# GpSimd computes 20 convolution taps of channel block 3 beside mixer A instead of 7 of block 0 beside mixer B; VectorE's taps, the splitting of the mixer B heads and two of their loads are rescheduled

## The chip, the cores and the metric

One core of one Trainium2 chip runs the whole program. The metric is device time in microseconds (us). Three runs of the kernel before gave 1787.27, 1788.92 and 1789.12 us, median 1788.92 us. A difference of about 0.2% (3.6 us) is what a measurement of this kernel can tell from no change.

## The reference, cut to what matters

Two layers of a decoder trunk, 512 tokens, model width 1024. Each layer mixes tokens in three branches, gates them, merges them, and is followed by a SwiGLU feed-forward stage.

```python
y_a = dsa_attention(qa, ka, va, qi, ki, wi)          # mixer A: 8 query heads, one shared k/v head, top-128 keys
y_b = causal_attention(q_full, k_full, v_b)          # mixer B: 8 heads of 96 (64 + 32 rotary), values of 64
# mixer C: GLU -> causal depthwise convolution of width 31 over 512 channels -> LayerNorm -> swish
h = a * sigmoid(g)
h = conv_general_dilated(h, conv_w, ..., feature_group_count=C_CH) + conv_b
y_c = silu(layer_norm(h, ln_g, ln_b))
gates  = sigmoid(gate_pre + b_gate)                  # three groups of 1024 columns
merged = gates[0] * (y_a @ w_branch[0]) + gates[1] * (y_b @ w_branch[1]) + gates[2] * (y_c @ w_branch[2])
```

## The kernel before, in words

Every product is float32 held as a high part (rounded to the PE's float32 type) and a low part (the rest), and takes three matmuls: high by high, high by low, low by high (`three`, L1231 to L1233). Weights arrive as tiles of 128 x 1024. Tile t goes from memory into `wraw[t % 2]` (SP's queue, `load`, L592), ScalarE (ACT) writes its high part `wh[t % 4]` (`high`, L806), GpSimd (POOL) writes its low part `wl[t % 4]` (`low`, L661). SP may load tile t only when the low part of tile t-2 is finished (`lo_ready`), since the raw buffer is then free.

**The attention stage** of a layer runs the 64 units (head, block of 128 queries) of both mixers in slots, one unit to a slot: slots 0 to 31 are mixer B (8 heads of 4 units), slots 32 to 63 mixer A. Between them PE does the gate projections: 24 weight tiles, T_GATE (T for short) to T+23, cut in "parts" of three matmuls, some 2.7 parts to a slot, so that a tile takes about three slots. In slot n PE computes the scores of unit n, turns (transposes) the probabilities of unit n-2, and, in slot 4h+6, multiplies the values of head h. The path of a unit is: PE score, VectorE (DVE) `mask` (L1752), ACT exponential (L844), DVE `inverse` (L1759), ACT `probabilities` (L851), PE turn (L1356), ACT high part `pt_h` (L860), DVE low part `pt_l` (L1767), PE `value` (L1400, waits for the low parts of the head's four units). The order of each engine is written out by hand: `attention_steps` makes one list for PE and ACT, DVE has its own loop over slots, POOL goes by weight tiles (t = T+n+3 is reached when ACT splits that tile, in the slot in which PE starts tile n).

**The heads of mixer B.** SP loads head h's queries and keys into `q_raw`/`k_raw[h % 2]` (`load_head`, L615 to L617) at a place in its queue given by `HEAD_AT` (behind the load of a certain weight tile), and not before the scores of head h-2 are finished (`head_free`: unit 4h-5). ACT makes the high parts: queries (`head_queries`, L815) ahead of the turned probabilities of a slot, keys (L820) and values (`head_values`, L824) after them, in the slot given by `PREP`: slot 4h-3. POOL makes the low parts (`HEAD_LOW_AT`, L702, L704) and those of the values (`V_LOW_AT`, L711).

**The convolution** of mixer C is 4 channel blocks of 31 taps. Of block 0, POOL does taps 0 to 6 (`POOL_TAPS`), one each beside tiles T+3 to T+9, into `th_conv`; a tap there is a product (L683) and an addition (L685). DVE does the other 117 taps as one instruction each (L1792), accumulating in a PSUM bank, one or two to a slot (`TAPS_AT`), blocks in the order 1, 0, 2, 3. It takes over POOL's sum with L1785. DVE also does the last quarter of mixer A's key selection in slots 2 to 13 (L1728, L1730), two steps a slot. POOL adds the finished blocks up for the mean (`CONV_ADD_AT`, L692), and DVE needs `keep_bias` (POOL, L718) from slot 33 on. The embeddings `praw` are loaded by ACT at the layer's start (L983) and are used only after the branches (L1072).

Layer 0's attention lies at 163 to 368 us of the span, layer 1's at 1049 to 1253 us.

Of the kernel before, what the change touches and what calls it, by code (L numbers as in the profile page):

```python
# [19 lines left out]
ALU = mybir.AluOpType  # L20
# [5 lines left out]
P = 128  # L26
# [94 lines left out]
PREP = {4 * h - 3: ("B", h) for h in range(2, BH)}  # L121
# [12 lines left out]
POOL_TAPS = 7  # L134
POOL_TAPS_AT = {T_GATE + LEAD + n: range(n, n + 1) for n in range(POOL_TAPS)}
# [4 lines left out]
V_LOW_AT = {T_GATE + LEAD + n: h for h, n in enumerate((0, 2, 3, 5, 6, 7, 9, 10))}  # L140
KA_LOW_AT = T_GATE + LEAD + 7
CONV_ORDER = (1, 0, 2, 3)
TAPS = [(j, k) for j in CONV_ORDER for k in range(POOL_TAPS if j == 0 else 0, CW)]
TAPS_AT, _taps = [], 0
for _slot in range(UNITS):
    _n = 1 if _slot <= KEEP_SLOT and _slot % 4 != 1 else 2
    TAPS_AT.append(TAPS[_taps:_taps + _n])
    _taps += _n
assert _taps == len(TAPS)

CONV_ADD_AT = {1: T_GATE + 17, 2: T_GATE + 21, 3: T_BR + 2}
# [62 lines left out]
def head_free(h):  # L214
# [4 lines left out]
HEAD_AT = {T_GATE + 2: (0, 1), T_GATE + 6: (2,), T_GATE + 8: (3,), T_GATE + 9: (4,), T_GATE + 10: (5,),  # L219
           T_GATE + 12: (6,), T_GATE + 13: (7,)}  # L220
# [104 lines left out]
V_FRONT, V_ATTN, V_CONV, V_LN1, V_LN2 = 127 - len(SELECT_LATE), 115 + len(SELECT_LATE), 5, 22, 22  # L325
# [29 lines left out]
def build(nc, x_t, ple_t, pos, freq, weights, params, out):  # L355
    with ExitStack() as ctx:
# [287 lines left out]
        def _(pool):  # L644
# [29 lines left out]
            def tap(layer, k):  # L674

                product, acc, h, w = th_conv[:, 0], th_conv[:, 1], hconv[:, 0, k:k + S], column("cw", k)
                at = layer * (POOL_TAPS - 1) + k
                if k == 0:
                    pool.wait_ge(conv_in, layer * CK + CK)
                    nc.gpsimd.tensor_scalar(acc, h, w, column("cb", 0), ALU.mult, ALU.add).then_inc(tapped, 1)  # L680
                    return
                pool.wait_ge(tapped, layer * POOL_TAPS + k)
                nc.gpsimd.tensor_scalar(product, h, w, None, ALU.mult).then_inc(product_ready, 1)  # L683
                pool.wait_ge(product_ready, at)
                nc.gpsimd.tensor_tensor(acc, acc, product, ALU.add).then_inc(tapped, 1)  # L685
# [8 lines left out]
            for layer in range(L):  # L694
# [3 lines left out]
                for t in range(T_GATE, T_OUT):  # L698
# [7 lines left out]
                    for k in POOL_TAPS_AT.get(t, ()):  # L706
                        tap(layer, k)
                    if t in V_LOW_AT:
                        n = V_LOW_AT[t]
                        pool.wait_ge(v_high, layer * BH + (n + 1))  # L710
                        nc.gpsimd.tensor_tensor(ukv_r[:, :, n * P + BN:n * P + P], ukv[:, :, n * P + BN:n * P + P],  # L711
                                                ukv_r[:, :, n * P:n * P + BN].bitcast(F32),
                                                ALU.subtract).then_inc(v_low, 1)
# [6 lines left out]
                    if t == KA_LOW_AT:  # L720
# [6 lines left out]
                                                ALU.subtract).then_inc(va_low, 1)  # L727
                    for j in range(1, CK):
# [63 lines left out]
        def _(act):  # L792
# [34 lines left out]
            def attention(layer, first):  # L827
# [42 lines left out]
                for kind, n in STEPS:  # L870
                    if kind == "part" and n[1] == 0:
                        high(T_GATE + n[0] + LEAD, first)
                    elif kind == "part" and n[1] == DK - 1:
                        g, j = GATE_ORDER[n[0]]
                        if (g, j) == (2, 2):
                            act.wait_ge(acc_taken, layer + 1)
# [75 lines left out]
            for layer in range(L):  # L952
                first = layer * TILES
                for kind, n in FRONT:
# [10 lines left out]
                    if kind == "heads":  # L965
# [3 lines left out]
                        for h in range(2):  # L969
                            head_values(layer, h)  # L970
                        continue
                    if kind == "tile":
                        if layer == 0 or n > 0:
                            high(n + LEAD, first)
                        if n == 1:
                            if layer == 0:
# [6 lines left out]
                            act.dma_start(praw[:], ple_t[layer]).then_inc(  # L983
                                ple_loaded, 16)
# [52 lines left out]

# [615 lines left out]
        def _(dve):  # L1653
# [82 lines left out]
            def attention(layer, last_conv_input):  # L1736
# [40 lines left out]
                def tap(j, k):  # L1777
# [3 lines left out]
                    if k == (POOL_TAPS if j == 0 else 0) and at:  # L1781
                        dve.wait_ge(conv_done, layer * CK + at)
                    if j == 0 and k == POOL_TAPS:
                        dve.wait_ge(tapped, layer * POOL_TAPS + POOL_TAPS)
                        v.scalar_tensor_tensor(acc, h, w, th_conv[:, 1], ALU.mult, ALU.add).then_inc(acc_taken, 1)  # L1785
# [588 lines left out]
```

## Time and profile before

| what | value |
|---|---|
| three runs | 1787.27, 1788.92, 1789.12 us (median 1788.92) |
| the profiled execution's own time | 1788.88 us |
| its span, first to last instruction | 1787.1 us |
| PE matmuls busy | 1752.0 us, 98% |
| DVE busy | 1280.4 us, 72% |
| ACT busy | 969.5 us, 54% |
| POOL busy | 817.5 us, 46% |
| mean granted PE clock | 0.993 |

The span is the time between the first and the last instruction that the profiler saw; the execution's own time is 1.8 us more. PE is busy nearly throughout, so the view to read is that of its few waits: each row names the line that waited, the line that released it, the total, the number of times and the longest. The timeline gives each instruction with its start and duration, and in brackets the idle time of its engine before it. "SPq" rows are the issues of transfers, not the transfers.

### The profile page before, as it was taken

How to read it: one execution, taken by the hardware profiler on the slowest of the kernel's cores; microseconds unless marked ns; L12 is line 12 of the kernel's file. 1: busy time of each engine (PE TensorE's matmuls, PEld its weight loads, DVE VectorE, ACT ScalarE, POOL GpSimd, SP SyncE). 2: the span in 40 equal slices, each digit the busy share in tenths (PEclk: the TensorE clock that was granted, in tenths of full speed). 3: DMA queues.
4: the chain of work that ended last, by engine and by line, in shares of the span. 5: the costliest groups of instructions: out<-in, count | busy, mean ns of one | idle time of the engine just before them, and what ended most of it. 6: DMA issues, size and time to landing. Idle time of an engine off the chain costs nothing. (4 is left out here: it accounts for less than half of the span.)

```text
span 1787.1 us, 29252 instructions
## 1 busy us (share of the span) xinstructions
PE 1752.0 (98%) x10142; PEld 1539.5 (86%) x10142; DVE 1280.4 (72%) x2483; ACT 969.5 (54%) x1909; POOL 817.5 (46%) x470
## 2 busy tenths in 40 slices
PE   9999999999999999999999999999999999999997
PEld 8878778878789999988898887788787899999886
DVE  6379879967799888813363897898777988887033
ACT  4545777843476565622244557777444665555222
POOL 5446762354433334354434567524444334334542
PEclk9999999999999999999999999999999999999999
DMA  6334222123333332243333332221233332322331
GB/s 191 103 93 123 70 73 61 60 71 94 98 114 108 109 106 98 93 118 106 95 99 102 98 105 70 86 60 60 77 103 100 103 114 96 119 95 96 117 98 69
DMA packets 50410, 171.92 MB, mean 96 GB/s; under 512 B 6240, under 2 KB 6496, under 8 KB 50272
## 3 DMA queue, kind: packets, MB, share of 16 engines
q1 hardware_dynamic: 49408, 168.84, 30.0%
q8 instruction: 82, 1.34, 0.3%
q10 hardware_dynamic: 864, 1.28, 0.3%
q14 instruction: 56, 0.46, 0.1%
HBM read 162.76 MB, written 2.10 MB: 92 GB/s over the span
## 5 line engine op out<-in xcount | busy, mean ns | idle before, releaser
L661 POOL TENSOR_TENSOR sb_wl<-sb_wraw,sb_wh 128x1024 fp32r<-128x1024 f32 x205 | 497.6, 2431 | 592.2 <-ACT sb_wh L806 566.4
L1231 PE MATMUL banks<-sb_xh,sb_wh 128*128 128x512 f32 (+1 forms) x1152 | 405.2, 352 | 1.8 <-ACT sb_h_qa L991 0.8
L1233 PE MATMUL banks<-sb_xh,sb_wl 128*128 128x512 f32 (+1 forms) x1152 | 390.6, 339 | 0.0
L1232 PE MATMUL banks<-sb_xl,sb_wh 128*128 128x512 f32 (+1 forms) x1152 | 390.0, 339 | 0.0
L806 ACT ACTIVATE sb_wh<-sb_wraw 128x1024 fp32r<-128x1024 f32 x199 | 210.3, 1058 | 261.5 <-PE banks L1233 160.3
L1233 PEld LDWEIGHTS banks<-sb_xh,sb_wl 128*128 128x128 f32 x1152 | 219.8, 191 | 24.4
L1231 PEld LDWEIGHTS banks<-sb_xh,sb_wh 128*128 128x128 f32 x1152 | 220.3, 191 | 23.4 <-issue 3.5
L1232 PEld LDWEIGHTS banks<-sb_xl,sb_wh 128*128 128x128 f32 x1152 | 220.7, 192 | 14.4
L1231 PE MATMUL banks<-sb_t_hi,sb_wh 128*128 128x256 f32 x768 | 217.7, 283 | 3.7 <-DVE banks L2204 3.7
L1233 PE MATMUL banks<-sb_t_hi,sb_wl 128*128 128x256 f32 x768 | 217.5, 283 | 0.0
L1232 PE MATMUL banks<-sb_t_lo,sb_wh 128*128 128x256 f32 x768 | 217.5, 283 | 0.0
L750 POOL TENSOR_TENSOR sb_wl<-sb_wraw,sb_wh 128x512 fp32r<-128x512 f32 x72 | 93.7, 1315 | 159.9 <-ACT sb_wh L1129 159.9
L1845 DVE TENSOR_TENSOR sb_u<-sb_u,banks 128x512 f32<-128x512 f32 x32 | 21.9, 686 | 197.4 <-PE banks L1233 197.4
L1792 DVE SCALAR_TENSOR_TENSOR banks<-sb_hconv,sb_par,banks 128x512 f32<-128x512 f32 x218 | 161.9, 743 | 0.4
L1231 PEld LDWEIGHTS banks<-sb_t_hi,sb_wh 128*128 128x128 f32 x768 | 147.7, 192 | 4.0 <-issue 4.0
L1232 PEld LDWEIGHTS banks<-sb_t_lo,sb_wh 128*128 128x128 f32 x768 | 147.6, 192 | 0.0
L1233 PEld LDWEIGHTS banks<-sb_t_hi,sb_wl 128*128 128x128 f32 x768 | 147.6, 192 | 0.0
L1231 PE MATMUL banks<-sb_hh,sb_wh 128*128 128x512 f32 x352 | 137.8, 391 | 0.0
L1232 PE MATMUL banks<-sb_hl,sb_wh 128*128 128x512 f32 x352 | 137.0, 389 | 0.0
L1233 PE MATMUL banks<-sb_hh,sb_wl 128*128 128x512 f32 x352 | 137.0, 389 | 0.0
L750 POOL TENSOR_TENSOR sb_wl<-sb_wraw2b,sb_wh 128x512 fp32r<-128x512 f32 x48 | 62.6, 1304 | 90.7 <-ACT sb_wh L1129 90.7
L2126 DVE TENSOR_TENSOR sb_wl<-banks,sb_wh 128x512 fp32r<-128x512 f32 x144 | 98.5, 684 | 3.6 <-ACT sb_wh L1129 3.5
(353 smaller groups left out, 4014.9 us busy)
## 6 DMA issues: line engine op xcount, KB each, us to landing
sb_wraw<-in_weights SPq DMA_DIRECT2D x256, 512.0 KB, 3.6
sb_wraw2a<-in_weights SPq DMA_DIRECT2D x24, 512.0 KB, 3.6
sb_wraw2b<-in_weights SPq DMA_DIRECT2D x24, 512.0 KB, 4.5
sb_u<-in_x SPq DMA_DIRECT2D x8, 256.0 KB, 6.7
sb_q_raw<-sb_qn_t SPq DMA_DIRECT2D x16, 128.0 KB, 2.4
sb_k_raw<-sb_kn_t SPq DMA_DIRECT2D x16, 128.0 KB, 2.3
out<-sb_u SPq DMA_DIRECT2D x8, 256.0 KB, 2.1
sb_praw<-in_ple ACTq DMA_DIRECT2D x2, 512.0 KB, 4.1
```

Source lines behind the costliest of these rows:

```text
L661: nc.gpsimd.tensor_tensor(wl[:, t % WS, :], wraw[:, t % 2, :], wh[:, t % WS, :].bitcast(F32), ALU.subtract).then_inc(lo_ready, 1)
L750: nc.gpsimd.tensor_tensor(ring(wl, n), raw_unit(kind, j), ring(wh, n).bitcast(F32), ALU.subtract).then_inc(a11_low if kind == "a11" else l ...
L806: nc.scalar.activation(wh[:, t % WS, :], wraw[:, t % 2, :], ACT.Copy).then_inc(hi_ready, 1)
L1231: nc.tensor.matmul(out, wh_, xh_, start=start, stop=False, skip_group_check=onto)
L1232: nc.tensor.matmul(out, wh_, xl_, start=False, stop=False, skip_group_check=onto)
L1233: return nc.tensor.matmul(out, wl_, xh_, start=False, stop=stop, skip_group_check=onto)
L1792: steps.done(v.scalar_tensor_tensor(acc, h, w, acc, ALU.mult, ALU.add))
L1845: v.tensor_tensor(u[:, j], u[:, j], psum[:, 2 + j % 2, :], ALU.add).then_inc(u_ready, 1)
L2126: v.tensor_tensor(ring(wl, n), raw_unit(kind, j), ring(wh, n).bitcast(F32), ALU.subtract).then_inc(unit_low, 1)
```

## The change

- POOL does taps 0 to 19 of block 3 (the last one that DVE comes to) instead of taps 0 to 6 of block 0. They come two to a tile beside T+13 to T+22, thus in slots 26 to 55, and after everything else of that tile but the block sums. Their buffers are the two halves of `praw` instead of `th_conv`. DVE takes the sum over in slot 57.
- DVE has 104 taps instead of 117: one to a slot up to slot 14 (before: two in slots 1, 5, 9 and 13), then 1.8 to a slot instead of 2.
- ACT makes the high parts of head h in slot 4h-4 instead of 4h-3, and at the start of the stage in the order queries, keys, values of head 0, then of head 1.
- POOL makes the low parts of a head's values directly after those of its queries and keys, not beside tiles of their own.
- SP loads head 3 behind tile T+7 (before T+8) and head 6 behind T+11 (before T+12).
- The low parts of mixer A's keys and values move from T+10 to T+13, `keep_bias` from T+11 to T+14; the sums of blocks 1 and 2 move from T+17 and T+21 to T+20 and T+25.
- `praw` is loaded after the attention stage, behind a wait for DVE having taken POOL's sum; ACT's wait for that before gate (2, 2) is gone.

```diff
-PREP = {4 * h - 3: ("B", h) for h in range(2, BH)}
+PREP = {4 * h - 4: ("B", h) for h in range(2, BH)}
...
-POOL_TAPS = 7
-POOL_TAPS_AT = {T_GATE + LEAD + n: range(n, n + 1) for n in range(POOL_TAPS)}
+POOL_TAPS, POOL_BLOCK = 20, 3
+POOL_TAPS_AT = {T_GATE + LEAD + 10 + n: range(2 * n, 2 * n + 2) for n in range(POOL_TAPS // 2)}
...
-V_LOW_AT = {T_GATE + LEAD + n: h for h, n in enumerate((0, 2, 3, 5, 6, 7, 9, 10))}
-KA_LOW_AT = T_GATE + LEAD + 7
+KA_LOW_AT = T_GATE + LEAD + 10
 CONV_ORDER = (1, 0, 2, 3)
-TAPS = [(j, k) for j in CONV_ORDER for k in range(POOL_TAPS if j == 0 else 0, CW)]
+TAPS = [(j, k) for j in CONV_ORDER for k in range(POOL_TAPS if j == POOL_BLOCK else 0, CW)]
 TAPS_AT, _taps = [], 0
 for _slot in range(UNITS):
-    _n = 1 if _slot <= KEEP_SLOT and _slot % 4 != 1 else 2
+    _later = _slot - KEEP_SLOT
+    _n = 1 if _later <= 0 else KEEP_SLOT + 1 - (KEEP_SLOT + 1 - len(TAPS)) * _later // (UNITS - 1 - KEEP_SLOT) - _taps
...
-CONV_ADD_AT = {1: T_GATE + 17, 2: T_GATE + 21, 3: T_BR + 2}
+CONV_ADD_AT = {1: T_GATE + 20, 2: T_BR + 1, 3: T_BR + 2}
...
-HEAD_AT = {T_GATE + 2: (0, 1), T_GATE + 6: (2,), T_GATE + 8: (3,), T_GATE + 9: (4,), T_GATE + 10: (5,),
-           T_GATE + 12: (6,), T_GATE + 13: (7,)}
+HEAD_AT = {T_GATE + 2: (0, 1), T_GATE + 6: (2,), T_GATE + 7: (3,), T_GATE + 9: (4,), T_GATE + 10: (5,),
+           T_GATE + 11: (6,), T_GATE + 13: (7,)}
...
-                product, acc, h, w = th_conv[:, 0], th_conv[:, 1], hconv[:, 0, k:k + S], column("cw", k)
+                product, acc = praw[:, 0], praw[:, 1]
+                h, w = hconv[:, POOL_BLOCK, k:k + S], column("cw", POOL_BLOCK * CW + k)
...
-                    for k in POOL_TAPS_AT.get(t, ()):
-                        tap(layer, k)
-                    if t in V_LOW_AT:
-                        n = V_LOW_AT[t]
-                        pool.wait_ge(v_high, layer * BH + (n + 1))
-                        nc.gpsimd.tensor_tensor(ukv_r[:, :, n * P + BN:n * P + P], ukv[:, :, n * P + BN:n * P + P],
-                                                ukv_r[:, :, n * P:n * P + BN].bitcast(F32),
+                        pool.wait_ge(v_high, layer * BH + (h + 1))
+                        nc.gpsimd.tensor_tensor(ukv_r[:, :, h * P + BN:h * P + P], ukv[:, :, h * P + BN:h * P + P],
+                                                ukv_r[:, :, h * P:h * P + BN].bitcast(F32),
                                                 ALU.subtract).then_inc(v_low, 1)
...
+                    for k in POOL_TAPS_AT.get(t, ()):
+                        tap(layer, k)
                     for j in range(1, CK):
...
-                        if (g, j) == (2, 2):
-                            act.wait_ge(acc_taken, layer + 1)
...
                             head_keys(layer, h)
-                        for h in range(2):
                             head_values(layer, h)
...
-                            act.dma_start(praw[:], ple_t[layer]).then_inc(
-                                ple_loaded, 16)
...
                 attention(layer, first)
 
-
+                act.wait_ge(acc_taken, layer + 1)
+                act.dma_start(praw[:], ple_t[layer]).then_inc(ple_loaded, 16)
                 act.wait_ge(value_out, layer * HEADS + HEADS)
...
-                    if j == 0 and k == POOL_TAPS:
+                    if j == POOL_BLOCK and k == POOL_TAPS:
                         dve.wait_ge(tapped, layer * POOL_TAPS + POOL_TAPS)
-                        v.scalar_tensor_tensor(acc, h, w, th_conv[:, 1], ALU.mult, ALU.add).then_inc(acc_taken, 1)
+                        v.scalar_tensor_tensor(acc, h, w, praw[:, 1], ALU.mult, ALU.add).then_inc(acc_taken, 1)
```

## Rows read from the trace of the kernel before

**Rows 1.** The page's first part: busy time, share and instructions by engine.

```profile
PE 1752.0 (98%) x10142; PEld 1539.5 (86%) x10142; DVE 1280.4 (72%) x2483; ACT 969.5 (54%) x1909; POOL 817.5 (46%) x470
```

**Rows 2.** Waits of PE, 160 to 400 us: in total, times, longest.

```profile
PE banks L1400 <- DVE sb_pt_l L1767: 7.0, 3, 3.7
```

**Rows 3.** Timeline of PE: the four long idle gaps, in brackets.

```profile
196.26 0.90 PE L1400 MATMUL banks<-sb_pt_h,sb_ukv_r 128*128 128x512 f32 x2 [3.67 <-DVE sb_pt_l L1767]
...
237.75 0.56 PE L1400 MATMUL banks<-sb_pt_h,sb_ukv_r 128*128 128x512 f32 x2 [3.04 <-DVE sb_pt_l L1767]
...
1082.22 0.90 PE L1400 MATMUL banks<-sb_pt_h,sb_ukv_r 128*128 128x512 f32 x2 [3.75 <-DVE sb_pt_l L1767]
...
1123.87 0.56 PE L1400 MATMUL banks<-sb_pt_h,sb_ukv_r 128*128 128x512 f32 x2 [2.67 <-DVE sb_pt_l L1767]
```

**Rows 4.** Timeline of ACT before the first gap, slots 8 and 9.

```profile
191.12 0.39 ACT L851 ACTIVATE sb_pbuf<-sb_pbuf,sb_small 128x128 f32<-128x128 f32 x1
194.37 0.63 ACT L815 ACTIVATE sb_q_h<-sb_q_raw 96x512 fp32r<-96x512 f32 x1 [2.86 <-DMA sb_q_raw<-sb_qr_t]
```

**Rows 5.** Timeline of POOL and SP before the first gap.

```profile
186.67 2.41 POOL L661 TENSOR_TENSOR sb_wl<-sb_wraw,sb_wh 128x1024 fp32r<-128x1024 f32 x1
...
189.11 0.33 SPq L592 DMA_DIRECT2D sb_wraw<-in_weights  x1
...
190.00 0.59 SPq L616 DMA_DIRECT2D sb_q_raw<-sb_qr_t  x1
```

**Rows 6.** PE by stretches: length, busy (instructions), granted clock, DMA share, GB/s.

```profile
196.30:202.30 6.00, 6.00 (x20) 0.60 0.24 81
237.80:243.80 6.00, 6.00 (x24) 0.72 0.38 118
1082.20:1090.20 8.00, 7.98 (x26) 0.60 0.28 88
...
1416.00:1426.00 10.00, 8.19 (x57) 0.83 0.32 107
```

**Rows 7.** DVE against PE in slot 8: the scores, and DVE's reading of them.

```profile
185.19 0.27 PE L1381 MATMUL banks<-sb_k_h,sb_q_l 96*128 96x128 f32 x1
...
187.66 0.28 DVE L1752 CUSTOM_DVE_ANT_0 sb_pbuf<-banks,sb_causal 128x128 f32<-128x128 f32 x1
```

**Rows 8.** DVE's taps of mixer B's half (163 to 268 us): ns min/median/max.

```profile
L1792 DVE SCALAR_TENSOR_TENSOR banks<-sb_hconv,sb_par,banks x49: 731/747/756, 167.3 to 267.3; 128x512 f32<-128x512 f32 x49
```

**Rows 9.** Head 2: issue of its rotary queries, ACT's step ahead of their new place.

```profile
172.16 0.60 SPq L616 DMA_DIRECT2D sb_q_raw<-sb_qr_t  x1
...
174.66 0.72 ACT L851 ACTIVATE sb_pbuf<-sb_pbuf,sb_small 128x512 f32<-128x512 f32 x1 [0.82 <-DVE sb_small L1759]
```

**Rows 10.** DMA issues, 201 to 203.2 us: KB each, us from issue to landing.

```profile
sb_q_raw<-sb_qr_t SPq DMA_DIRECT2D x1, 64.0 KB, 2.0
```

**Rows 11.** POOL: a weight low in mixer A's half, then its lines (ns).

```profile
262.72 2.40 POOL L661 TENSOR_TENSOR sb_wl<-sb_wraw,sb_wh 128x1024 fp32r<-128x1024 f32 x1 [5.76 <-ACT sb_wh L806]
...
L683 POOL TENSOR_SCALAR sb_th_conv<-sb_hconv,sb_par x12: 1555/1560/1588, 170.2 to 1110.8; 128x512 f32<-128x512 f32 x12
...
L685 POOL TENSOR_TENSOR sb_th_conv<-sb_th_conv x12: 1275/1290/1299, 171.8 to 1112.5; 128x512 f32<-128x512 f32 x12
...
L718 POOL TENSOR_SCALAR sb_work<-sb_work x6: 1084/1498/1923, 240.6 to 1129.5; 128x256 f32<-128x256 f32 x2, 128x384 f32<-128x384 f32 x2, 128x512 f32<-128x512 f32 x2
```

**Rows 12.** DVE: second tap of slot 57; the line that takes POOL's sum over.

```profile
342.02 0.74 DVE L1792 SCALAR_TENSOR_TENSOR banks<-sb_hconv,sb_par,banks 128x512 f32<-128x512 f32 x1
...
L1785 DVE SCALAR_TENSOR_TENSOR banks<-sb_hconv,sb_par,sb_th_conv x2: 1478/1666/1855, 231.3 to 1117.8; 128x512 f32<-128x512 f32 x2
```

**Rows 13.** End of the attention stage: POOL's last block sum, PE's use of it.

```profile
365.96 1.30 POOL L692 TENSOR_TENSOR sb_conv_sum<-sb_conv_sum,sb_hconv 128x512 f32<-128x512 f32 x1
...
368.44 1.02 PE L1525 MATMUL banks<-sb_conv_sum,sb_ones_d 128*128 128x512 f32 x2
```

**Rows 14.** ACT's issue of the embeddings' load at the start of layer 0.

```profile
26.67 0.45 ACTq L983 DMA_DIRECT2D sb_praw<-in_ple  x1
```

More of the change, by code:

```diff
@@ L322 @@
         CONV_PLACE[(T_CONV if _j < 2 else T_U + 2) + 2 * _j + _v] = (_j, _v)
-V_FRONT, V_ATTN, V_CONV, V_LN1, V_LN2 = 127 - len(SELECT_LATE), 115 + len(SELECT_LATE), 5, 22, 22
+V_FRONT, V_ATTN, V_CONV, V_LN1, V_LN2 = 127 - len(SELECT_LATE), 102 + len(SELECT_LATE), 5, 22, 22
 VS_ATTN = V_FRONT
@@ L679, in tap @@
                     pool.wait_ge(conv_in, layer * CK + CK)
-                    nc.gpsimd.tensor_scalar(acc, h, w, column("cb", 0), ALU.mult, ALU.add).then_inc(tapped, 1)
+                    nc.gpsimd.tensor_scalar(acc, h, w, column("cb", POOL_BLOCK), ALU.mult, ALU.add).then_inc(tapped, 1)
                     return
@@ L1780, in tap @@
                     h, w = hconv[:, j, k:k + S], column("cw", j * CW + k)
-                    if k == (POOL_TAPS if j == 0 else 0) and at:
+                    if k == (POOL_TAPS if j == POOL_BLOCK else 0) and at:
                         dve.wait_ge(conv_done, layer * CK + at)
-                    if j == 0 and k == POOL_TAPS:
+                    if j == POOL_BLOCK and k == POOL_TAPS:
                         dve.wait_ge(tapped, layer * POOL_TAPS + POOL_TAPS)
-                        v.scalar_tensor_tensor(acc, h, w, th_conv[:, 1], ALU.mult, ALU.add).then_inc(acc_taken, 1)
+                        v.scalar_tensor_tensor(acc, h, w, praw[:, 1], ALU.mult, ALU.add).then_inc(acc_taken, 1)
                         dve.wait_ge(acc_taken, layer + 1)
```

## Prediction, made before the changed kernel ran

> **What bounds the kernel now.** First the page's busy times [rows 1]: PE works in 1752.0 of 1787.1 us. Such a kernel gets faster only where PE waits or runs below its full clock, so work taken off another engine is worth nothing by itself. I take all times against the profiled execution: span 1787.1 us, own time 1788.88 us, 0.04 us below the median of the three runs, so that the result can be set against the median directly.
>
> Then PE's waits. Of its 35 idle us, 7.0 lie in layer 0's attention stage, in one line: the value matmul, waiting for DVE's low part of the turned probabilities [rows 2]. The timeline resolves this into gaps: 3.67 and 3.04 us in layer 0, 3.75 and 2.67 us in layer 1 [rows 3]. They come before `value(1)` (slot 10) and `value(4)` (slot 22), the same two heads in both layers. The rest of the waits are small or stand in stages that the change doesn't touch.
>
> The releaser named is DVE, but what ended last is earlier in the chain. At the first gap ACT has nothing to do for 2.86 us: it waits for the queries of head 3 to land, and the turned probabilities of head 1, which `value(1)` needs, stand behind that copy in its list [rows 4]. Why do the queries come late? SP issued them at 190.00, directly behind the load of tile T+8, issued at 189.11. That load could go no sooner, since POOL finished the low part of T+6 at 186.67 + 2.41 = 189.08 [rows 5]. POOL in turn stood at a convolution tap and at value lows before it. The queries took until 194.37, 4.4 us, since they share the transfer engines with the 512 KB ahead of them. The second gap is head 6, loaded behind T+12 in the same way. These are exactly the heads that the change moves up a tile.
>
> Each gap has a second price. Behind three of the four the granted clock is at half of full speed (1.2 instead of 2.4 GHz) for a while: its mean is 0.60 over 6 us, 0.72 over 6 us and 0.60 over 8 us, all of it busy [rows 6]. Work lost to that: 6 x 0.40 + 6 x 0.28 + 8 x 0.40 = 2.4 + 1.7 + 3.2 = 7.3 us. I count nothing for the fourth.
>
> **The change part by part.** *Head 3 behind T+7, head 6 behind T+11.* The load ahead is then a tile older. Head 3 is then held only by the scores of unit 7, one slot ahead of those at 185.19 [rows 7], thus at about 182.5, and head 6 by those of unit 19; each lands before ACT comes to it. All four gaps go: 3.67 + 3.04 + 3.75 + 2.67 = 13.1 us, and the clock's 7.3 us with them. Gain 20.4 us, if nothing takes their place. SP's next weight loads now stand behind a wait for scores (T+8 behind unit 7, T+12 behind unit 19), but ACT splits a tile three slots or more after that, against some 4 us for a load: nothing lost.
>
> *ACT's high parts a slot ahead.* The load of head h waits for the scores of unit 4h-5, so its slack to ACT shrinks by a slot, some 3 us. The tightest is head 2: rotary queries issued at 172.16, and ACT ready for them in slot 4 at 174.66 + 0.63 = 175.3 [rows 9]. At 2.0 us to land [rows 10] they are there at 174.2, at the 4.4 us of the crowded case at 176.6. That is 0 to 1.3 us of waiting, in a slot whose turned probabilities no value matmul needs next. The copies (0.63 us for the queries, about as much for the keys, less for the values, 1.4 us together as they overlap) leave the slot before `value(h-2)`, where the query copy stood in the critical place, and lengthen the slot before. Nothing lost there, except in slot 8. There they meet the split of T+7 and the copies of mixer A's keys. `probabilities(8)`, at 191.12 in before [rows 4], would come 1.4 us later, 192.5. From the query copy's start to the value matmul it took 196.26 - 194.37 = 1.89 us, of which the copy itself was 0.5 to 0.6 and is now gone. `value(1)` would then start at 192.5 + 0.3 + 1.3 = 194.1, where PE wants it at 196.26 - 3.67 = 192.6: a gap of 1.5 us, with PE's wait for `probabilities(8)` up to 1.8.
>
> *Fewer taps on DVE up to slot 14* work against that. In slot 8 DVE takes up the scores at 187.66, though they were complete at 185.19 + 0.27 [rows 7]: DVE is 2.2 us behind PE, and ACT waits for DVE. Two taps of 0.75 us [rows 8] leave before slot 8 (slots 1 and 5), thus up to 1.5 us of that lag. What stays of the gap in slot 10 is between 0 and 1.8 us per layer. I take 0.5, as both effects are of one size and part of the DVE gain may end in waiting for scores: 1.0 us for both layers. In slot 20 the same copies meet T+11's split, but the value matmul is two slots off, and DVE has no key selection left.
>
> *POOL, mixer B's half.* Seven taps of 1.56 + 1.29 us leave, with 0.1 us between them 2.9 us each [rows 11]. Worth nothing by itself; it makes the low parts of T+5 to T+9, and with them SP's loads, earlier, which is a second cover for the same gaps. The two value lows now at T+2 put T+3's low part 1.5 us later, and its tile is used five slots on.
>
> *POOL, mixer A's half.* A tile now takes 2.4 + 2 x 2.9 = 8.2 us, against a tile's three slots, 8.5 us (2.83 us each: 28 slots from 262.72 to 342.02 [rows 11, 12]). From T+14's low part at 262.72 [rows 11] to the last tap: nine low parts 21.5, `keep_bias` 3 x 1.5 = 4.5, eighteen taps 52.2, one block sum 1.1, together 79.3 us, that is 342.0. DVE asks for the sum in the second place of slot 57, at 342.02 [rows 12]. So this has no margin, but it need not have any: DVE would wait 0 to 1 us, the value matmul of slot 58 needs a low part made earlier in slot 57, and the next is four slots on. Cost 0, bounds 0 and 1 us a layer. `keep_bias` is ready at 262.72 + 2.4 + 4.5 = 269.6; T+14 is split late in slot 29, and slot 33 begins three slots on, after 270.
>
> Here a rule of the skill bears. Row first: the instruction that takes POOL's sum over took 1.48 and 1.86 us, where the other taps take 0.75 [rows 8, 12]. The Trainium skill (SBUF — State Buffer, Who interferes with whom) says that a DVE instruction with two SBUF inputs contends with a GpSimd instruction that reads SBUF, and that the loser blocks for the whole instruction, while one with at most one SBUF input does not contend. By that the ordinary taps (one input in PSUM) are safe beside GpSimd's twenty, and the takeover in slot 57 can lose one weight low part, 2.4 us. The trace agrees with both. It changes DVE's lateness, not my sum.
>
> *End of the stage.* POOL's sum of block 2 (1.1 us) now comes before T+26's low part and the last sum. That ended at 365.96 + 1.30 = 367.3, and will at 368.35; PE's use of it starts at 368.44, its weight load a little sooner [rows 13]. Cost 0.2 us a layer, 0.4 in all (bounds 0 and 1.1 a layer). Without the room, what is late next is the mean that DVE needs.
>
> *The embeddings' load.* Its issue takes 0.45 us of ACT's queue [rows 14], now ahead of the copies behind the attention stage, on which a sum that PE waits for depends. The issue can run beside the last gate's activation: 0 to 0.45 us a layer, I take 0.1, 0.2 in all. Landing is far from its use. Its leaving the front and ACT's dropped wait give nothing.
>
> **Sum.** 1788.88 - 13.1 - 7.3 + 1.0 + 0.4 + 0.2 = 1770.1 us.
>
> **The rivals.**
> A. *The gap shrinks but stays.* ACT's heavier slots (8 above all, 20 by its likeness) or late landings keep PE waiting some 1.8 us a layer in slot 10 and up to as much in slot 22, and a lowered clock goes with some of it. For: slot 8's arithmetic above leaves 0 to 1.8; DVE no longer gets the 3.5 us rest that the gap gave it. Against: DVE's lag falls by the taps. Price: 1.3 us more a layer in slot 10 gives 1772.7; with the same in slot 22 and one or two lowered clocks of 1.7 to 2.4 us each, 1775 to 1781.
> B. *Slower, through GpSimd's twenty taps.* If a tap beside the busy DVE took over 3.5 us instead of 2.9, the twenty would end 12 us late, DVE would stand in slot 57, and after a slack of some 2 us PE with it: 20 x 0.6 - 2 = 10 us a layer, 20 for both: 1790. It decides from 3.5 us a tap. Against it: product and addition spread by only 2% over twelve, beside a busy DVE [rows 11]. The same price comes if weight lows get so late that SP's loads hold ACT, which needs a delay of over 5 us.
> C. *It does not do what it says.* Another order of SP's queue, or the score wait of heads 3 and 6, puts the landing where it was: 1788 us. Against: the releases by scores lie 6 us before the former issue.
> D. *A little better.* After a gap of DVE's in each feed-forward stage the clock falls in layer 1 only, mean 0.83 over 10 us [rows 6], 1.7 us. Everything moves by some 9 us or more; if that fall goes too and slot 10 closes, 1767.4, or with the small costs at zero 1766.8.
>
> **How the numbers follow.** Chances: forecast with its bounds (1768 to 1774) 0.62, D 0.12, A beyond that 0.17, C 0.04, B 0.05. The predicted time is the likeliest case's, 1770.1. The range is 1766.5 to 1777.5: it holds D, the forecast and the nearer half of A, and leaves out the far half of A, B and C, under 0.2. What a measurement can tell is 0.2%, 3.6 us. Faster by more: forecast, D and A, 0.91. Within: C, 0.04. Slower: B, 0.05.
>
> **What would show it.** In the changed trace: PE's long waits at the value matmul gone or under 1 us, ACT's wait for head 3's and head 6's queries gone, head 3's queries issued at about 183.5 and not beside a weight load; the granted clock full through both attention stages. POOL's busy time moves from mixer B's half to mixer A's, DVE's takeover in slot 57 longer than 1.4 us. A wait of PE for `probabilities(8)` or before `value(1)` of over 1.5 us would show slot 8's step wrong; idle time of DVE over 3 us in slot 57, POOL's margin; an ACT wait for queries at the other heads, the slack of the earlier splitting.

## The result, and the profile after

The changed kernel takes **1775.83 us** (1775.53 to 1777.82, four runs) against 1789.02 us for the kernel before (1787.27 to 1790.84, four runs of the same chip): ratio 0.9926, 95% interval 0.9914 to 0.9939. The forecast was 1770.1 us with a range of 1766.5 to 1777.5. It has the sign right and its range holds the time, but of the 18.8 us that the sum promised, 13.2 came. The profiled execution (own time 1775.63 us) has a span of 1773.8 us, 13.3 us less than before, so its trace can be asked where the missing 5.6 us are.

The page's busy times of the changed kernel, which answer to [rows 1]:

```profile
PE 1744.9 (98%) x10142; PEld 1531.6 (86%) x10142; DVE 1267.6 (71%) x2457; ACT 969.4 (55%) x1909; POOL 891.9 (50%) x522
```

PE has the same 10142 instructions, is busy 7.1 us less (they run at full clock) and idle 6.2 us less (the gaps, less what came in their place). DVE is 12.8 us less busy and POOL 74.4 us more: the taps. PE's waits from 155 to 400 us, which answer to [rows 2] (columns: in total, times, longest):

```profile
PE banks L1351 <- ACT sb_pbuf L850: 3.2, 3, 1.4
PE banks L1395 <- DVE sb_pt_l L1762: 0.4, 2, 0.3
PE banks L1530 <- POOL sb_csq_sum L693: 0.4, 1, 0.4
PE banks L1520 <- POOL sb_conv_sum L693: 0.4, 1, 0.4
```

The value matmul's long waits (L1395) are gone, as forecast; 0.4 us in all is left. But the `turn` of the probabilities (L1351) now waits 3.2 us, and the timeline shows where:

```profile
192.10 0.33 PE L1351 MATMUL banks<-sb_ident,sb_pbuf 128*128 128x128 f32 x1 [0.95 <-ACT sb_pbuf L850]
193.31 0.56 PE L1395 MATMUL banks<-sb_pt_h,sb_ukv_r 128*128 128x512 f32 x2 [0.18 <-DVE sb_pt_l L1762]
...
339.58 0.55 PE L1351 MATMUL banks<-sb_ident,sb_pbuf 128*128 128x128 f32 x3 [0.81 <-ACT sb_pbuf L850]
343.21 0.66 PE L1351 MATMUL banks<-sb_ident,sb_pbuf 128*128 128x128 f32 x4 [1.45 <-ACT sb_pbuf L850]
362.06 1.13 PE L1520 MATMUL banks<-sb_conv_sum,sb_ones_d 128*128 128x512 f32 x2 [0.41 <-POOL sb_conv_sum L693]
```

The first two are slot 10, the next two come behind slot 57, the last is the end of the stage. Layer 1 has the same ones behind slot 57 (0.81 and 1.46 us at 1218.52 and 1222.15 us). The clock in the places of [rows 6] (columns: length, PE busy, granted clock, DMA share, GB/s):

```profile
192.30:198.30 6.00, 5.82 (x29) 1.00 0.42 122
228.00:234.00 6.00, 6.00 (x33) 1.00 0.40 113
1071.00:1079.00 8.00, 7.66 (x39) 1.00 0.40 110
1404.00:1414.00 10.00, 8.09 (x66) 1.00 0.34 107
```

Full in all four. (The last one stands 12 us earlier than in [rows 6], as the work does: PE's gap ends at 1406.16 us.) POOL's load went where the change puts it. Two stretches of the changed kernel, mixer B's half and mixer A's half of layer 0 (columns: length, busy time of PE, PEld, DVE, ACT and POOL with instructions, clock, DMA):

```profile
155.00:260.00 105.00, 103.76 (x536) 86.41 (x535) 90.12 (x250) 79.72 (x185) 65.64 (x45) 1.00 0.30 86
260.00:366.00 106.00, 103.07 (x532) 84.91 (x531) 84.42 (x205) 80.01 (x180) 88.17 (x56) 1.00 0.21 65
```

POOL is at 65.6 and 88.2 us, where the same times of the kernel before had 78.1 and 38.4. The account below compares the start of the same PE instruction in both traces, both layers together:

| term | forecast | in the traces |
|---|---|---|
| the four gaps | -13.1 | -13.0 |
| granted clock, mixers | -7.3 | -6.6 |
| granted clock, feed-forward of layer 1 | (rival D) | -1.4 |
| slot 10 | +1.0 | +1.4 |
| slots 59 to 61, behind slot 57 | 0 | **+5.8** |
| conv sum at the end of the stage | +0.4 | +1.0 |
| embeddings' load on ACT's queue | +0.2 | 0.0 |
| start of the program and small steps | 0 | -0.3 |
| sum | -18.8 | -13.1 |

One term carries the miss. DVE of the changed kernel in slot 57 (columns: start us, duration us; in brackets the idle time before and who ended it):

```profile
332.09 0.15 DVE L1754 RECIPROCAL sb_small<-sb_small 128x1 f32<-128x1 f32 x1
333.93 2.82 DVE L1780 SCALAR_TENSOR_TENSOR banks<-sb_hconv,sb_par,sb_praw 128x512 f32<-128x512 f32 x1 [1.68 <-POOL sb_praw L686]
336.96 0.56 DVE L1747 CUSTOM_DVE_ANT_0 sb_pbuf<-banks,sb_work 128x384 f32<-128x384 f32 x1 [0.21 <-DVE banks L1780]
```

POOL of the same kernel, from T+14's low part to the last tap and the low part behind it:

```profile
252.88 2.41 POOL L661 TENSOR_TENSOR sb_wl<-sb_wraw,sb_wh 128x1024 fp32r<-128x1024 f32 x1 [0.71 <-ACT sb_wh L805]
...
332.54 1.29 POOL L686 TENSOR_TENSOR sb_praw<-sb_praw 128x512 f32<-128x512 f32 x1
333.79 2.41 POOL L661 TENSOR_TENSOR sb_wl<-sb_wraw,sb_wh 128x1024 fp32r<-128x1024 f32 x1
```

And ACT's next exponential:

```profile
337.56 0.62 ACT L843 ACTIVATE sb_pbuf<-sb_pbuf,sb_small 128x384 f32<-128x384 f32 x1 [4.09 <-DVE sb_small L1747]
```

DVE is ready at 332.24 and waits 1.68 us for POOL's last tap. Then the takeover (L1780) takes 2.82 us, where an ordinary tap takes 0.75 [rows 8]. Only behind it does DVE read the next scores (L1747), 3.96 us late: 1.68 us of waiting for POOL, 2.07 more than an ordinary tap, and 0.21 in which DVE waits for its own takeover to be complete. ACT's exponential stands for that, and PE's turns stand for ACT. Against the kernel before, PE's instructions fall back there by 2.9 us in either layer, 0.98 and 1.60 of it at the two turns shown above (whose waits of 0.81 and 1.45 us are what the timeline shows as long idle time); the rest of the 3.96 us is taken up by slack.

### The profile page after: what moved, and what is told of

It is laid out like the page before. It is cut to its first block and busy times, and to the rows that moved or that the text cites. A ratio compares the mean times of both kernels' runs of the same rounds, so it can differ in the third digit from the quotient of the medians.

```text
span 1773.8 us, 29278 instructions
## 1 busy us (share of the span) xinstructions
PE 1744.9 (98%) x10142; PEld 1531.6 (86%) x10142; DVE 1267.6 (71%) x2457; ACT 969.4 (55%) x1909; POOL 891.9 (50%) x522
## 5 line engine op out<-in xcount | busy, mean ns | idle before, releaser
L1787 DVE SCALAR_TENSOR_TENSOR banks<-sb_hconv,sb_par,banks 128x512 f32<-128x512 f32 x192 | 143.0, 745 | 0.5
```

Of the source, the lines that this page charges most:

```text
L1787: steps.done(v.scalar_tensor_tensor(acc, h, w, acc, ALU.mult, ALU.add))
```

## The experiments

Two questions were open. Which of the change's parts closed the gaps? And is slot 57's cost POOL's lateness, the long takeover, or something else? The times against the kernel before, each batch with its own runs of it:

| kernel | us, median | ratio to before, 95% |
|---|---|---|
| changed kernel | 1775.83 | 0.9926 [0.9914, 0.9939] |
| a_old_loads | 1775.92 | 0.9936 [0.9922, 0.9949] |
| b_loads_alone | 1771.10 | 0.9909 [0.9893, 0.9924] |
| d_wait | 1771.92 | 0.9911 [0.9896, 0.9926] |
| c_18_wait | 1768.33 | 0.9892 [0.9877, 0.9907] |
| e_18_only | 1769.24 | 0.9890 [0.9875, 0.9905] |
| f_old_prep | 1775.31 | 0.9926 [0.9913, 0.9940] |
| g_taps_alone | 1774.97 | 0.9925 [0.9911, 0.9938] |
| h_18_old_prep | 1767.05 | 0.9883 [0.9868, 0.9899] |
| i_taps_early | 1770.19 | 0.9901 [0.9885, 0.9916] |
| j_16_old_prep | 1768.22 | 0.9889 [0.9874, 0.9904] |
| k_head6_alone | 1779.77 | 0.9950 [0.9937, 0.9964] |
| m_head3_alone | 1781.17 | 0.9958 [0.9944, 0.9972] |

### What closed the gaps

**a_old_loads**: the changed kernel with the loads where they were.

```diff
-HEAD_AT = {..., T_GATE + 7: (3,), ..., T_GATE + 11: (6,), T_GATE + 13: (7,)}
+HEAD_AT = {..., T_GATE + 8: (3,), ..., T_GATE + 12: (6,), T_GATE + 13: (7,)}
```

> The changed kernel with one edit undone: the loads of head 3 again behind the weight load of tile 8 instead of tile 7, those of head 6 behind tile 12 instead of tile 11. Theory (the gaps are closed by the earlier loads): GpSimd has no taps left between these loads, so head 3's queries are issued somewhat earlier than in the kernel before (about 183.7 us, landing with 4.4 us more near 188.1, half a microsecond after they are wanted), and head 6's come some 2.4 us late. The gap before slot 20 comes back in part, with or without a fall of the clock behind it: 1 to 6 us over the changed kernel, 1777 to 1782 us. Rival (the earlier loads are the whole cure, the taps' move no part of it): both gaps return in full, about 1789 us. Second rival (the taps' move alone cures it and the loads were not needed): no change against the changed kernel, 1775.8 us.

Measured: 1775.92 us, the changed kernel's time. My theory fell, and the second rival held: with the taps off POOL in mixer B's half, the moved loads are not needed. SP issues head 3's rotary queries at 183.98 us (expected 183.7), and ACT waits 0.44 us for them, about as expected; the damage is small, PE's wait in slot 10 being 1.10 us where the changed kernel has 0.95. Head 6's queries, which I had expected 2.4 us late, are issued at 221.19 us in layer 0, and ACT has no wait for them.

**g_taps_alone**: also the high halves as before, so that only the taps' move, with the value lows and conv sums that go with it, is left.

```diff
-PREP = {4 * h - 4: ("B", h) for h in range(2, BH)}
+PREP = {4 * h - 3: ("B", h) for h in range(2, BH)}
```

> The changed kernel with two edits undone, the loads of heads 3 and 6 and the high halves: only the taps' move (with the values' low halves and the conv sums that go with it) is left. Theory (in the kernel before the loads are late because GpSimd's taps hold back the low halves that free SyncE's weight buffers; without the taps there the loads come in time by themselves): as the changed kernel within 1 us, 1775 to 1777 us. Rival (one of the two other edits is enough, but not none): one gap of 2 to 4 us a layer returns with the fall of the clock behind it, 1780 to 1789 us.

Measured: 1774.97 us, at the lower end of the theory's range. SP's queue of this kernel, against [rows 5]:

```profile
185.42 0.33 SPq L592 DMA_DIRECT2D sb_wraw<-in_weights  x1
185.80 0.47 SPq L615 DMA_DIRECT2D sb_q_raw<-sb_qn_t  x1
186.31 0.59 SPq L616 DMA_DIRECT2D sb_q_raw<-sb_qr_t  x1
```

Its ACT, against [rows 4]:

```profile
190.61 0.64 ACT L814 ACTIVATE sb_q_h<-sb_q_raw 96x512 fp32r<-96x512 f32 x1 [0.37 <-DMA sb_q_raw<-sb_qr_t]
```

The order of the queue is the old one: the queries stand right behind a weight load and take 4.3 us to land as before. But that load could start at 185.42 instead of 189.11, since POOL finished its low part at 185.4 without taps in its list. ACT's wait is 0.37 us instead of 2.86, and PE's before `value(1)` 0.66 instead of 3.67. This edit also gives DVE lighter slots, but they are not what closes this gap: from the query copy to the value matmul it takes 192.51 - 190.61 = 1.90 us here and took 1.89 in the kernel before. Only the copy's start has moved.

**b_loads_alone**: the kernel before with nothing but the two loads moved (the first diff, the other way round).

> The kernel before with only the loads of heads 3 and 6 moved up by one tile; taps, values' low halves, high halves, the conv's sums and the ACT-queue transfer are as before. Theory (the gaps came from late transfers alone): the four gaps of 3.67, 3.04, 3.75 and 2.67 us go, and the clock falls behind them with them, 13.1 + 7.3 us; nothing of the new cost at slot 57 is there, and some 0.5 to 1 us of lateness at slot 10 may stay per layer: 1768 to 1771 us, faster than the changed kernel by 5 to 8 us. Rival (GpSimd's seven taps beside mixer B are a part of what makes the loads late, since its low halves free the weight buffers that SyncE waits for): the loads stay 1 to 2 us late in each place, half of the gaps stays and the clock still falls: 1778 to 1785 us. Second rival (the gain was VectorE's relief): under 4 us of gain, over 1785 us.

Measured: 1771.10 us, 0.1 us above the theory's range, and below the changed kernel: no run of the one reaches those of the other. The gain is 17.3 us by the medians. All four gaps are gone and the clock is full. PE's waits from 155 to 400 us:

```profile
PE banks L1400 <- DVE sb_pt_l L1767: 1.6, 3, 0.7
PE banks L1535 <- POOL sb_csq_sum L692: 0.5, 1, 0.5
PE banks L1356 <- ACT sb_pbuf L851: 0.2, 1, 0.2
```

With g this says that **either** edit alone closes the gaps. They are covers for the same transfer and don't add. The two lines of loads bring the whole of it; the taps' move brings the same and slot 57's cost with it.

**f_old_prep**: the changed kernel with only the high halves a slot later again (the diff of g).

> The changed kernel with the high halves of a mixer-B head again a slot later (slot 4h - 3 instead of 4h - 4); all else as changed. Theory (the earlier high halves are not what closed the gaps; they load ScalarE in slot 8 and cost the 0.95 us at slot 10): the time stays within 1 us of the changed kernel, rather below, 1774.5 to 1776 us, with the wait at slot 10 in the place of 0.95 + 0.18 us changed to 0.16 + 0.70 us as in the kernel b_loads_alone. Rival (the low halves behind the late high halves come late for the head's first scores, since GpSimd follows ScalarE in another order now): new waits at the heads' first slots, 1777 to 1782 us.

Measured: 1775.31 us, no measurable difference. In its trace PE's wait for `probabilities(8)`, 0.95 us in the changed kernel, is gone, and the one before `value(1)` is 0.17. So the earlier high halves close no gap, and are what leaves slot 10's residue: against f, the changed kernel's PE falls back 1.2 us there in layer 0 and 0.45 us in layer 1, which is too little to show in the medians.

**k_head6_alone** and **m_head3_alone**: the kernel before with one head's loads moved.

```diff
 k: T_GATE + 12: (6,)  ->  T_GATE + 11: (6,)
 m: T_GATE + 8: (3,)   ->  T_GATE + 7: (3,)
```

> The kernel before with only the loads of head 6 moved up by a tile; head 3's stay late. Theory (the two places are independent, each costs its gap and a fall of the clock where there is one): the waits of 3.04 and 2.67 us at slot 22 go, with the clock fall behind the first of them (about 1.6 us); those of 3.67 and 3.75 us at slot 10 stay with their falls: 7.3 us less than before, 1781 to 1782.5 us. Rival (head 3's lateness is what makes head 6 late, or the freed time is lost at the next gap): under 3 us of gain, over 1785 us.

> The kernel before with only the loads of head 3 moved up by a tile; head 6's stay late. Theory (independent places): the waits of 3.67 and 3.75 us at slot 10 go, with the clock falls behind both (2.1 and 2.9 us) and some of it back as the 0.7 us at slot 10: 10 to 12 us less than before, 1777 to 1779 us, with about 3 us of wait left at slot 22 and the clock fall behind it. Rival (ending head 3's gap makes head 6 as much later as TensorE is earlier there, since SyncE's buffers come free no earlier): slot 22 grows by 2 to 3 us a layer, 1781 to 1785 us.

Measured: k 1779.77 us (9.2 less than its runs of before, expected about 7), m 1781.17 us (7.8 less, expected 10 to 12). Both theories had the mechanism and missed the size, k by 1.2 us and m by 2.2 us beyond their ranges. m's time lies in the range of its rival, but that one's mechanism did not come: slot 22 should have grown by 2 to 3 us a layer, and its gaps are 2.96 and 2.97 us where they were 3.04 and 2.67. 9.2 + 7.8 = 17.0, against 17.3 for both at once: the places are independent in sum. But what each costs isn't fixed. PE's gap in front of head 6's value matmul in layer 1 of m:

```profile
1114.62 0.90 PE L1400 MATMUL banks<-sb_pt_h,sb_ukv_r 128*128 128x512 f32 x2 [2.97 <-DVE sb_pt_l L1767]
```

And the clock around it, PE by a stretch with the columns of [rows 6]:

```profile
1114.00:1124.00 10.00, 9.38 (x42) 0.83 0.31 85
```

In the kernel before, this gap was 2.67 us [rows 3] and the clock behind it was full; here it is 2.97 and the clock goes to half for a while, which takes back 10 x 0.17 = 1.7 us of m's gain. In k, slot 10 of layer 1 has 3.87 us of wait where before had 3.75, but the clock behind it is 0.83 over 10 us, 1.7 us lost, where before lost 3.2. The price of a gap in clock thus does not follow from its length, nor from its place in the program, and a price read from one trace holds for that trace.

### What slot 57 costs

**d_wait**: the changed kernel, where POOL waits with the low part behind its last taps until DVE has taken the sum. Nothing else moves.

```diff
                 for t in range(T_GATE, T_OUT):
+                    if t == T_GATE + 23:
+                        pool.wait_ge(acc_taken, layer + 1)
                     low(t, first)
```

> The changed kernel with one wait more: before the low half that GpSimd computes behind its last pair of taps, it waits until VectorE has taken over the sum. Removes only that the two run side by side; that the last pair of taps comes 1.7 us late at VectorE stays. Theory (of slot 57's 2.9 us a layer, the larger part is that the takeover takes 2.82 us beside GpSimd's low half instead of the 0.75 us of an ordinary tap): the takeover falls to about 0.75 to 0.9 us, VectorE is 2 us earlier, the three waits of slots 59 to 61 shrink from 0.24 + 0.98 + 1.66 to about 1 us a layer, and the low half comes 0.8 us later, where nobody is short of it: 1771.5 to 1773.5 us. Rival (the takeover's long time is its own, from its operands, not from the company): it stays at 2.8 us and the low half only comes later: 1775.8 to 1778 us. Second rival (only the lateness of the taps counts, the contention is hidden in VectorE's slack): takeover short, time unchanged at 1775.8 us.

Measured: 1771.92 us, 3.9 less than the changed kernel (and 4.0 less than a_old_loads, run in the same batch, which has the changed kernel's slot 57; no run of the two reaches that of d_wait). DVE in its slot 57:

```profile
333.67 0.76 DVE L1782 SCALAR_TENSOR_TENSOR banks<-sb_hconv,sb_par,sb_praw 128x512 f32<-128x512 f32 x1 [1.68 <-POOL sb_praw L686]
```

POOL there:

```profile
332.27 1.30 POOL L686 TENSOR_TENSOR sb_praw<-sb_praw 128x512 f32<-128x512 f32 x1
334.51 2.41 POOL L661 TENSOR_TENSOR sb_wl<-sb_wraw,sb_wh 128x1024 fp32r<-128x1024 f32 x1 [0.94 <-DVE banks L1782]
```

The wait for POOL is the same 1.68 us, the takeover is down from 2.82 to 0.76 us. Its length was the company of the low part, and not its operands. Of PE's waits behind slot 57 only 0.45 us is left in layer 0. An added wait made the kernel faster: it keeps POOL idle for 0.94 us in a place where POOL has time.

**c_18_wait** and **e_18_only**: 18 taps on POOL, with and without that wait.

```diff
-POOL_TAPS, POOL_BLOCK = 20, 3
+POOL_TAPS, POOL_BLOCK = 18, 3
```

> The changed kernel with 18 taps on GpSimd instead of 20 (two taps go back to VectorE, 1.5 us of its time in slots where it has time to spare or not) and the same wait as in the kernel d_wait. The last pair of GpSimd's taps is a slot earlier, so neither the lateness nor the company of the low half is left. Theory (slot 57's cost is lateness and company together): the waits of slots 59 to 61 go, 2.9 us a layer, and VectorE's two additional taps cost under 1 us a layer: 1770 to 1772 us. Rival (VectorE itself is late there, whatever GpSimd does): the waits stay, with the two taps added: 1776 to 1779 us.

> The changed kernel with 18 taps on GpSimd instead of 20, and without the wait of the kernel c_18_wait. Theory (moving the last pair of taps a slot forward is enough by itself): in c_18_wait GpSimd stood 2.94 us idle before its low half, so without the wait that low half runs from about 327.2 to 329.6 us and is over when VectorE takes the sum at 329.3 us; the takeover takes 0.8 to 1.2 us and the time is that of c_18_wait, 1768 to 1769 us. Rival (the wait is needed too): the takeover meets the low half, takes 1.5 us or more, and 0.5 to 2 us a layer come back: 1769.5 to 1772 us.

Measured: 1768.33 and 1769.24 us, equal within their intervals; c is 1.7 us under its forecast, e 0.2 over. Compared instruction by instruction, PE of e's profiled execution loses nothing against c's in either attention stage; it is 0.4 us behind before layer 0's begins, and loses 1.3 us in the feed-forward stage of layer 0, to half clock behind a gap. With two taps less POOL's sum is ready before DVE asks, and the waits of slots 59 to 61 are gone. So is the conv sum's 0.41 us. PE's waits of c_18_wait, 155 to 400 us:

```profile
PE banks L1353 <- ACT sb_pbuf L852: 0.5, 1, 0.5
PE banks L1532 <- POOL sb_csq_sum L693: 0.5, 1, 0.5
PE banks L1397 <- DVE sb_pt_l L1764: 0.4, 2, 0.3
```

I had expected the low part of e to be over when DVE takes the sum. It wasn't: it waited for ACT's split of its tile and began 0.28 us *behind* the takeover. DVE of e:

```profile
329.74 0.76 DVE L1780 SCALAR_TENSOR_TENSOR banks<-sb_hconv,sb_par,sb_praw 128x512 f32<-128x512 f32 x1
```

POOL of e:

```profile
330.02 2.73 POOL L661 TENSOR_TENSOR sb_wl<-sb_wraw,sb_wh 128x1024 fp32r<-128x1024 f32 x1 [2.43 <-ACT sb_wh L805]
```

Now the takeover is short and the low part takes 2.73 instead of 2.41 us. The step was wrong, the time right.

**i_taps_early**: all 20 taps, each pair a weight tile earlier in POOL's list.

```diff
-POOL_TAPS_AT = {T_GATE + LEAD + 10 + n: range(2 * n, 2 * n + 2) ...}
+POOL_TAPS_AT = {T_GATE + LEAD + 9 + n: range(2 * n, 2 * n + 2) ...}
```

> The changed kernel, all 20 taps kept on GpSimd, but each pair a weight tile earlier in its queue. Theory (what costs at slot 57 is when the last pair ends, not how many taps GpSimd takes): the last pair ends some 8 us earlier, near 325.5 us, VectorE finds the sum ready at slot 57, no low half runs beside the takeover unless by chance: 0.76 us and no wait, the waits of slots 59 to 61 go, 1768 to 1770 us. Rival (the first pairs now meet GpSimd's work at the end of mixer B and the wide low halves there, and the loads or the first scores of mixer A come late): one new wait of 1 to 3 us a layer in their place, 1772 to 1777 us.

Measured: 1770.19 us, 0.2 over the theory's range (the profiled span is 1766.7, as c_18_wait's 1766.5; the four runs go from 1768.46 us at a mean granted clock of 0.998 to 1772.15 at 0.995). The number of taps is not what costs, their end is: 326.06 + 1.29 = 327.35 us here (expected about 325.5), well ahead of DVE. The takeover still meets a low part, by its tail. DVE:

```profile
331.85 1.04 DVE L1780 SCALAR_TENSOR_TENSOR banks<-sb_hconv,sb_par,sb_praw 128x512 f32<-128x512 f32 x1
```

POOL:

```profile
329.92 2.41 POOL L661 TENSOR_TENSOR sb_wl<-sb_wraw,sb_wh 128x1024 fp32r<-128x1024 f32 x1 [0.20 <-ACT sb_wh L805]
```

**h_18_old_prep** is c_18_wait with the high halves as before (the diff of g), **j_16_old_prep** the same with 16 taps.

> The kernel c_18_wait with the high halves a slot later, as in the kernel before. Theory (the earlier high halves cost ScalarE a little at slot 10, 0.55 + 0.18 us a layer there): 1767.5 to 1768.5 us, equal to c_18_wait within 0.5 us. Rival (with the high halves late, low halves come late): 1769 to 1774 us.

> The kernel h_18_old_prep with 16 taps on GpSimd. Theory (with the sum in time, GpSimd is off the path and VectorE has room for two taps more, 2 x 0.75 us a layer beside TensorE's work): 1767 to 1768 us, no difference. Rival (VectorE is next: each tap that comes back costs a part of its 0.75 us): 1768.5 to 1770 us, with new waits of TensorE for VectorE in mixer A.

Measured: 1767.05 and 1768.22 us. h lies 0.45 us under the theory's range, j 0.22 us above it and under the rival's; PE has no new waits for DVE in j's trace, so the two are taken as equal. h has the lowest median of all and is faster than both the changed kernel (the intervals 0.9868 to 0.9899 and 0.9914 to 0.9939 don't meet) and the kernel before, by 1.2%. Among c, e, h, i and j the intervals overlap, so which of them is best stays open; so does whether b_loads_alone, with its two lines, is really slower than these (0.9893 to 0.9924).

## Why the prediction was right, and where not

**What bounds the kernel: right.** Four gaps and the lowered clock were nearly all that any of these kernels won: 13.0 us and 8.0 us came back here, 21.1 in all, and h, the fastest, is 21.7 us under its runs of before.

**Which edit closes the gaps: half right.** I gave it to the moved loads and called POOL's relief "a second cover for the same gaps". b shows the first, g the second, and both are enough. That the second cover is a full one I didn't see, and so I did not ask whether the price of the taps' new place was worth paying at all.

**The clock: right, by luck in part.** 6.6 us in the mixers instead of 7.3, and the feed-forward's fall went too, which I had put to rival D and left out of the sum. That it went was luck: such a fall stands in five of the fourteen profiled executions, those of d, e, g, m and the kernel before. It hides 1.4 us of the miss. k and m show that this term isn't a sum of fixed prices.

**Slot 10: right mechanism, small miss in size.** 1.4 us instead of 1.0 for both layers. f shows that it comes from the earlier high halves, as argued. ACT waited 1.50 us for head 2's queries in layer 0, slightly over the 0 to 1.3 given, and that was not quite free: `value(0)` in slot 6 came 0.35 us later than in f. Layer 1, where ACT had no such wait, shows no such step.

**Slot 57: the step that failed,** 0 us in the sum with bounds of 0 and 1 us a layer, 2.9 us measured. My own sign for it, idle time of DVE over 3 us there, would have missed it: the idle time was 1.68. The step failed in three places, each by its own number.
1. *POOL's count.* I had 79.3 us from T+14's low part to the end of the last tap. It took 332.54 + 1.29 - 252.88 = 80.95 us. A pair of taps is 5.95 us (from 260.15 to 266.10 in the trace), not 2 x 2.9, and nine pairs make 1.35 us of that. The 1.65 us missing from the count are DVE's wait of 1.68. A chain of eighty microseconds that was to meet its deadline to the hundredth had an error of 2%, and this could be known: "no margin" should have been priced as a wait.
2. *The takeover.* I named its price, "one weight low part, 2.4 us", and then wrote that it "changes DVE's lateness, not my sum". d shows that it alone is 3.9 us of the kernel's time; in the traces PE's instructions come 2.05 us (layer 0) and 2.13 us (layer 1) earlier behind slot 57 without it. The Trainium skill (SBUF — State Buffer, Who interferes with whom) had it right: a DVE instruction with two SBUF inputs contends with a GpSimd instruction that reads SBUF. The trace agrees: 2.82 us in company, 0.76 alone.
3. *Who needs DVE.* I looked at who reads DVE's low parts (the value matmuls) and found them made earlier or four slots off. But DVE also reads the scores, for ACT's exponentials and PE's turns, and those have no such slack: of 3.96 us of lateness 2.9 reached PE.

With two taps less both halves of the cost went: c takes 7.5 us off the changed kernel. d's part, the company, is 3.9. The other 3.6 can be read from the traces of d and c, which lie 4.0 us apart: POOL's lateness is 0.84 us in either layer, 1.7 in all; the conv sum 0.8; a fall of the clock in the feed-forward stage of layer 0, which d's profiled execution has and c's hasn't, 1.3; the remaining 0.2 lies at the start and in small steps. So of slot 57's 5.8 us about 4.2 are company, and the rest is lateness.

**Conv sum at the end: too low,** 0.5 instead of 0.2 us a layer, inside its bounds. **The embeddings' load: nothing.** It takes 0.33 us of ACT's queue and PE's next wait did not grow.

**The chances.** Faster by over 0.2% held. The time lies outside the forecast's own bounds, 1768 to 1774 us; the range holds it only because it reached into rival A, whose waits (1.8 us a layer in slot 10, as much in slot 22) did not come. That is luck. The true cause of the shortfall was in no rival. B was the nearest, DVE standing in slot 57, but it let the cost begin at 3.5 us a tap, with 2 us of slack assumed. It began with the taps at their old duration.

## What to carry to other kernels

When a change has two edits against one late transfer, price each alone: here two moved lines of loads gave more than the whole change. When work moves to a slower engine up to the moment of its deadline, count the chain from start to start, price a margin of zero as a wait, and follow the waiting engine's **whole** list to see who stands behind it. And look at what runs beside the instruction that takes the result over: the order of two instructions on two engines was worth 3.9 us here.

## What the runs showed of the hardware

**DVE's takeover stands until the POOL instruction it met is through.** In the fourteen traces 18 takeovers met one, and each ended 0.55 or 0.56 us behind it, whether it took 1.03 or 2.82 us; the other ten took 0.74 to 0.76 us. The takeover in the kernel before:

```profile
231.35 1.85 DVE L1785 SCALAR_TENSOR_TENSOR banks<-sb_hconv,sb_par,sb_th_conv 128x512 f32<-128x512 f32 x1
```

POOL of the kernel before at that time:

```profile
231.36 1.29 POOL L722 TENSOR_TENSOR sb_ka_l<-sb_ka_t,sb_ka_h 128x512 fp32r<-128x512 f32 x1
232.60 1.18 POOL L725 TENSOR_TENSOR sb_idx_r<-sb_h_idx,sb_idx_r 128x256 fp32r<-128x256 f32 x1
```

| kernel | POOL's instruction ends | takeover ends | difference |
|---|---|---|---|
| before | 231.36 + 1.29 = 232.65 | 233.20 | 0.55 |
| changed | 333.79 + 2.41 = 336.20 | 336.75 | 0.55 |
| i_taps_early | 329.92 + 2.41 = 332.33 | 332.89 | 0.56 |

And the next in line pays in turn: POOL's L725 above took 1.18 us, where the same operation took 0.74 in the changed kernel (at 247.63 us), and e's low part took 2.73 instead of 2.41. The Trainium skill (SBUF — State Buffer, Who interferes with whom) puts it as "Issue order, not op shape, decides who blocks". The changed kernel and e_18_only, the same two instructions in either order, agree: with POOL first by 0.14 us DVE took 2.82 us and POOL 2.41, with DVE first by 0.28 us DVE took 0.76 and POOL 2.73. (In the kernel before, the two records start within 0.01 us of each other, and the value low ahead still ran until 231.39 us; which was issued first can't be read there.) Ordinary taps, which have one input in PSUM, took 0.73 to 0.76 us in all fourteen traces, beside POOL's low parts or not.

**The clock behind a gap is not a function of the gap.** In the attention stages half clock followed gaps of 2.96 to 4.11 us, and not the gap of 2.67 us in the kernel before; but what it cost was between 1.7 and 3.2 us, and 3.75 us of idle time in one kernel cost more than 3.87 us at the same place in another. Shorter gaps can be followed by it too. Each feed-forward stage has one, 1.67 to 1.87 us long, 28 in the fourteen traces. Five of them have half clock behind them, all of 1.81 to 1.87 us, but others of 1.86 and 1.87 us have not. PE of g_taps_alone and of the changed kernel around such a gap of 1.86 us in layer 1 (length, busy, granted clock, DMA share, GB/s):

```profile
1404.00:1414.00 10.00, 9.03 (x63) 0.83 0.31 107
1404.00:1414.00 10.00, 8.09 (x66) 1.00 0.34 107
```

Nor is it fixed for a kernel. The five runs of f_old_prep took 1773.91 and 1773.97 us at a mean granted clock of 0.998, 1775.31 and 1775.62 at 0.997, and 1777.10 at 0.996. Where two of the kernels above lie 1 or 2 us apart, this alone can be the difference. What decides it was not tried.
